# Sink layer of a decoder trunk: second queries by token tile, output weights split later, rotations of three operations

### What is the reference?

```python
def _rope(x, cos, sin):
    x1, x2 = xf[..., :half], xf[..., half:]
    return jnp.concatenate([x1 * c - x2 * s, x2 * c + x1 * s], axis=-1)

def _swa_mixer(x, w_in, sinks, w_out, cos, sin):      # 16 query heads, 2 key/value heads, 64 wide
    h = x @ w_in
    q = _rope(h[..., :nq].reshape(bsz, S, 16, 64), cos, sin)
    k = _rope(h[..., nq:nq + nkv].reshape(bsz, S, 2, 64), cos, sin)
    v = h[..., nq + nkv:].reshape(bsz, S, 2, 64)
    # window of 128; softmax over the keys and one sink logit per head
    o, _ = _banded_attention(q, k, v, 127, sinks)
    return o.reshape(bsz, S, nq) @ w_out
```

### Which lines change?

- A rotation takes three operations in place of five: one multiplication of all columns with the cosines, one of the swapped halves with a table that holds the signed sines (-s, s), one sum. This holds for every rotation, those of the dilated layer too.
- The first queries are transposed only after the first token tile of the second queries has been projected. The four units of the second queries run by token tile: all four for tile 0, then all four for tile 1. The logits of steps 0 and 1 are put between the second and third unit of tile 1.
- VectorE rotates the second queries in two places: tile 0 ahead of the first scores, tile 1 after `normalize(1)`. The result goes to a buffer of its own (`q1t`). Their transposes come after `tr(1)` and `av(0)`.
- The output units are split later. VectorE splits up to unit 9 ahead of the first queries' rotation (before: up to unit 11), up to unit 11 ahead of the rotation of tile 0 of the second queries, unit 12 ahead of the first scores, and units 13, 14 and 15 in steps 2, 3 and 4 (before: all up to 15 ahead of the first scores). ScalarE splits units 12 and 13 ahead of the first exponentials and 14 and 15 in steps 1 and 2.

```diff
@@ constants
-("cq", 64), ("sq", 64), ("nsq", 64), ("ck", 64), ("sk", 64), ("nsk", 64),
+("cq", 64), ("rq", 128), ("ck", 64), ("rk", 128),
@@ buffers
+        q1t = qT[:, 2].rearrange("p c s -> p (c s)").rearrange("p (t n) -> p t n", t=NT)
@@ ScalarE, swa
-                to(u0, 12)
+                to(u0, 10)
                 copy_t("swa", i, "kv", 0, 0)
-                to(u0, 15)
+                to(u0, 12)
                 copy_t("swa", i, "q", 0, 0)
-                to(u0, 16)
+                to(u0, 14)
                 exps(0)
                 for s in range(STEPS):
                     if s + 1 < STEPS:
                         exps(s + 1)
+                    evacuate(s)
                     if s == 1:
                         copy_t("swa", i, "q", 1, 0)
-                    evacuate(s)
                     if s == 4:
                         half_out(0)
+                    if 1 <= s <= 2:
+                        to(u0, 14 + s)
                     if s >= 6:
                         to(u0, 11 + s)
@@ VectorE, rotate
-                for w in range(2):
-                    dve.tensor_tensor(a[:, :, w, :], v[:, :, w, :], c, ALU.mult)
-                dve.tensor_tensor(b[:, :, 0, :], v[:, :, 1, :], ns, ALU.mult)
-                own(dve.tensor_tensor(b[:, :, 1, :], v[:, :, 0, :], s, ALU.mult))
+                dve.tensor_tensor(ra[:, 0:n * HD].rearrange("p (g d) -> p g d", d=32), v.rearrange("p (g d) -> p g d", d=32), c, ALU.mult)
+                own(dve.tensor_tensor(rb[:, 0:n * HD].rearrange("p (h w d) -> p h w d", w=2, d=32),
+                                      v.rearrange("p (h w d) -> p h w d", w=2, d=32)[:, :, ::-1, :], r, ALU.mult))
                 for d in dst:
                     ins = dve.tensor_tensor(d, ra[...], rb[...], ALU.add)
@@ VectorE, swa
                 def second_q(t):
-                    dve.wait_ge(w_used, ends["q", i, 1, 0])
-                    rotate([qk[:, t, :]...], bank_of("swa", "q", 1) + t, 8, ("cq", "sq", "nsq"), t)
+                    if t == 0:
+                        dve.wait_ge(acc_ready.sem, acc_ready.at("q", i))
+                    else:
+                        dve.wait_ge(w_used, ends["q", i, 1, 0])
+                    rotate([q1t[:, t, :]...], bank_of("swa", "q", 1) + t, 8, ("cq", "rq"), t)
                 to(u0, 8)
                 tokens("swa", "kv", i, 0, 0)
+                to(u0, 10)
+                tokens("swa", "q", i, 0, 0)
                 to(u0, 12)
-                tokens("swa", "q", i, 0, 0)
-                to(u0, 16)
+                second_q(0)
+                to(u0, 13)
                 scores(0)
                 scores(1)
                 for s in range(STEPS):
                     normalize(s)
                     if s == 5:
                         half_out(0)
+                    if s == 1:
+                        second_q(1)
+                        dve.sem_inc(tok_done.sem, 1)
                     if s + 2 < STEPS:
                         scores(s + 2)
-                    if s == 0:
-                        second_q(0)
-                        second_q(1)
-                        dve.sem_inc(tok_done.sem, 1)
+                    if 2 <= s <= 4:
+                        to(u0, 12 + s)
@@ TensorE, swa
-                run(q0[3:4] + q1[0:2], False)
-                head_t("swa", i, "q", 0, 0)
-                run(q1[2:3], False)
-                pe.wait_ge(th_done.sem, th_done.at("q", i, 0, 0))
-                z(0)
-                z(1)
-                run(q1[3:4], False)
+                run(q0[3:4], False)
+
+                def first_steps(t, n):
+                    if (t, n) == (1, 0):
+                        head_t("swa", i, "q", 0, 0)
+                    if (t, n) == (1, 2):
+                        pe.wait_ge(th_done.sem, th_done.at("q", i, 0, 0))
+                        z(0)
+                        z(1)
+                run(q1, True, y=(3,), before=first_steps)
                 for s in range(STEPS):
                     if s == 2:
                         pe.wait_ge(th_done.sem, th_done.at("q", i, 1, 0))
                     if s + 2 < STEPS:
                         z(s + 2)
-                    if s == 1:
-                        head_t("swa", i, "q", 1, 0)
                     tr(s)
                     if s:
                         av(s - 1)
+                    if s == 1:
+                        head_t("swa", i, "q", 1, 0)
```

More of the change, by code:

```diff
@@ L55 @@
 for _name, _n in (("ident", P), ("lower", P), ("ones", P), ("kill", 2 * P), ("swa", 3 * P),
-                  ("dil", 2 * DW), ("cq", 64), ("sq", 64), ("nsq", 64), ("ck", 64), ("sk", 64), ("nsk", 64),
+                  ("dil", 2 * DW), ("cq", 64), ("rq", 128), ("ck", 64), ("rk", 128),
                   ("sink", 16)):
@@ L335, in build_program @@
                     t_ready.note("kv", i, 0, 0), t_ready.note("q", i, 0, 0)
+                    acc_ready.note("q", i)
                     for s in range(STEPS):
-                        if s == 1:
-                            t_ready.note("q", i, 1, 0)
                         if s == STEPS - 1:
@@ L342, in build_program @@
                         t_ready.note("e", i, s), eT_done.note(i, s)
+                        if s == 1:
+                            t_ready.note("q", i, 1, 0)
                     acc_ready.note("o", i, 1)
@@ L640, in half_out @@
                     act.activation(xh[:, 4 * hh:4 * hh + 4], swa_o(hh), ACT.Copy).then_inc(th_done.sem, 1)
+                to(u0, 10)
+                copy_t("swa", i, "kv", 0, 0)
                 to(u0, 12)
-                copy_t("swa", i, "kv", 0, 0)
-                to(u0, 15)
                 copy_t("swa", i, "q", 0, 0)
-                to(u0, 16)
+                to(u0, 14)
                 exps(0)
@@ L879, in rotate @@
             def rotate(dst, bank, n, cs, t):
[L881 to L884, removed]
-                for w in range(2):
-                    dve.tensor_tensor(a[:, :, w, :], v[:, :, w, :], c, ALU.mult)
-                dve.tensor_tensor(b[:, :, 0, :], v[:, :, 1, :], ns, ALU.mult)
-                own(dve.tensor_tensor(b[:, :, 1, :], v[:, :, 0, :], s, ALU.mult))
+                c = const(cs[0])[:, t * 32:(t + 1) * 32].unsqueeze(1).broadcast_to((P, 2 * n, 32))
+                r = const(cs[1])[:, t * HD:(t + 1) * HD].rearrange("p (w d) -> p w d", w=2).unsqueeze(1).broadcast_to((P, n, 2, 32))
+                v = ps[:, bank, 0:n * HD]
+                dve.tensor_tensor(ra[:, 0:n * HD].rearrange("p (g d) -> p g d", d=32), v.rearrange("p (g d) -> p g d", d=32), c, ALU.mult)
+                own(dve.tensor_tensor(rb[:, 0:n * HD].rearrange("p (h w d) -> p h w d", w=2, d=32),
+                                      v.rearrange("p (h w d) -> p h w d", w=2, d=32)[:, :, ::-1, :], r, ALU.mult))
                 for d in dst:
@@ L907, in tokens @@
                             d = kvt[:, t, :].rearrange("p (h w d) -> p h w d", h=2, w=2)
-                            rotate([d[:, :, 0, :], d[:, :, 1, :]], pair + t, 2, ("ck", "sk", "nsk"), t)
+                            rotate([d[:, :, 0, :], d[:, :, 1, :]], pair + t, 2, ("ck", "rk"), t)
                         else:
                             rotate([qk[:, t, :].rearrange("p (h d) -> p h d", d=HD)], pair + t, 8,
-                                   ("cq", "sq", "nsq") if what == "q" else ("ck", "sk", "nsk"), t)
+                                   ("cq", "rq") if what == "q" else ("ck", "rk"), t)
                     if kind == "sb":
@@ L1000, in second_q @@
                 def second_q(t):
-                    dve.wait_ge(w_used, ends["q", i, 1, 0])
-                    rotate([qk[:, t, :].rearrange("p (h d) -> p h d", d=HD)], bank_of("swa", "q", 1) + t, 8, ("cq", "sq", "nsq"), t)
+                    if t == 0:
+                        dve.wait_ge(acc_ready.sem, acc_ready.at("q", i))
+                    else:
+                        dve.wait_ge(w_used, ends["q", i, 1, 0])
+                    rotate([q1t[:, t, :].rearrange("p (h d) -> p h d", d=HD)], bank_of("swa", "q", 1) + t, 8, ("cq", "rq"), t)
                 def half_out(hh):
@@ L1240, in head_t @@
                 pair = head_bank(kind, what, hh)
+                src = kvt if what == "kv" else q1t if (kind, hh) == ("swa", 1) else qk
                 for t in range(NT):
-                    ins = transposes((kvt if what == "kv" else qk)[:, t, :], 2 if what == "kv" else 4, pair + t, t)
+                    ins = transposes(src[:, t, :], 2 if what == "kv" else 4, pair + t, t)
                 ins.then_inc(t_ready.sem, 1)
@@ L1550, in constants @@
     rows = lambda m: np.concatenate([m[0:P], m[P:S]], 1)
-    for name, m in (("cq", c * HD ** -0.5), ("sq", s * HD ** -0.5), ("nsq", -s * HD ** -0.5), ("ck", c), ("sk", s), ("nsk", -s)):
+    for name, m in (("cq", c * HD ** -0.5), ("rq", np.concatenate([-s, s], 1) * HD ** -0.5), ("ck", c), ("rk", np.concatenate([-s, s], 1))):
         put(name, rows(m))
```

### What did one profiled run look like?

How to read it: one execution, slowest core, us unless ns; L and a number is a source line. 1 busy time by engine, 2 the same in 40 slices (tenths; PEclk the granted TensorE clock), 3 DMA queues, 4 the chain that set the end, 5 groups by cost and what they waited for, 6 DMA issues and landing times.

```text
span 2261.4 us, 26415 instructions
## 1 busy us (share of the span) xinstructions
PE 2225.7 (98%) x10756; PEld 1825.0 (81%) x10756; DVE 1328.7 (59%) x1658; ACT 1084.7 (48%) x1340; POOL 18.1 (1%) x53
## 2 busy tenths in 40 slices
PE   8999999999999899999999999999999999999999
PEld 6888878888888678888888878878887888888887
DVE  5446575456545864556556766765556545666545
ACT  5444564445444654445444453454445444565433
POOL 0000000000000000000000000000000000000000
PEclk9999999999999999999999999999999999999999
DMA  8564546555654356547564544536565654546553
GB/s 290 185 189 149 173 134 207 189 187 186 209 182 149 131 175 204 177 145 235 178 207 137 184 141 136 189 113 222 177 195 173 214 189 155 168 149 204 176 187 109
DMA packets 212937, 401.45 MB, mean 178 GB/s; under 512 B 12368, under 2 KB 30928, under 8 KB 212688
## 3 DMA queue, kind: packets, MB, share of 16 engines
q1 hardware_dynamic: 212816, 399.76, 54.0%
HBM read 398.66 MB, written 1.05 MB: 177 GB/s over the span
## 4 chain that ended last, share of the span: by engine, by line
PE 89%; DVE 5%; ACT 2%; DMA 2%; issue 1%; POOL 0%; SPq 0%; ACTq 0%; DVEq 0%; POOLq 0%
PE ps L1102 26%; PE ps L1103 25%; PE ps L1104 25%; PE ps L1145 4%; DVE wl L771 2%; PE ps L1210 1%; PE ps L1209 1%; PE ps L1208 1%; ACT wh L499 1%; DMA raw<-in_ffn_w_in 1%; DMA raw<-in_ple_w_gate 1%; PE ps L1326 1%; PE ps L1429 1%; PE ps L1345 1%; DMA raw<-in_swa_w_out 0%
## 5 line engine op out<-in xcount | busy, mean ns | idle before, releaser
L771 DVE TENSOR_TENSOR wl<-raw,wh 128x1024 fp32r<-128x1024 f32 x730 | 867.1, 1222 | 479.8 <-ACT wh L499 475.1
L499 ACT ACTIVATE wh<-raw 128x1024 fp32r<-128x1024 f32 x730 | 752.6, 1058 | 595.1 <-PE ps L1104 416.0
L1102 PE MATMUL ps<-wh,xh 128*128 128x512 f32 x2064 | 813.0, 394 | 4.7 <-DVE xl L778 4.7
L1104 PE MATMUL ps<-wh,xl 128*128 128x512 f32 x2064 | 803.5, 389 | 0.0
L1103 PE MATMUL ps<-wl,xh 128*128 128x512 f32 x2064 | 803.2, 389 | 0.0
L1102 PEld LDWEIGHTS ps<-wh,xh 128*128 128x128 f32 x2064 | 388.7, 188 | 86.1 <-DVE xl L778 6.4
L1104 PEld LDWEIGHTS ps<-wh,xl 128*128 128x128 f32 x2064 | 388.3, 188 | 81.3
L1103 PEld LDWEIGHTS ps<-wl,xh 128*128 128x128 f32 x2064 | 388.8, 188 | 76.6
L1102 PE MATMUL ps<-wh,hth 128*128 128x512 f32 x736 | 289.1, 393 | 2.0 <-DVE htl L784 2.0
L1104 PE MATMUL ps<-wh,htl 128*128 128x512 f32 x736 | 286.8, 390 | 0.0
L1103 PE MATMUL ps<-wl,hth 128*128 128x512 f32 x736 | 286.5, 389 | 0.0
(11 more groups left out here) (109 smaller groups left out, 1118.4 us busy)
## 6 DMA issues: line engine op xcount, KB each, us to landing
raw<-in_ffn_w_in SPq DMA_DIRECT2D x352, 512.0 KB, 4.7
raw<-in_ffn_w_out SPq DMA_DIRECT2D x176, 512.0 KB, 4.4
raw<-in_dil_w_in SPq DMA_DIRECT2D x72, 512.0 KB, 4.4
raw<-in_sb_w_in SPq DMA_DIRECT2D x48, 512.0 KB, 4.6
raw<-in_ple_w_gate SPq DMA_DIRECT2D x32, 512.0 KB, 4.8
raw<-in_sb_w_out SPq DMA_DIRECT2D x16, 512.0 KB, 5.0
gb<-in_ln_g SPq DMA_DIRECT2D x12, 512.0 KB, 6.0
gb<-in_ln_b SPq DMA_DIRECT2D x12, 512.0 KB, 6.6
```

The costliest lines, as they stand in the source:

```text
L499: act.activation(wh[:, u % RING, :], raw[:, u % RAWS, :], ACT.Copy).then_inc(hi_done, 1)
L771: dve.tensor_tensor(wl[:, u % RING, :], raw[:, u % RAWS, :], wh[:, u % RING, :].bitcast(F32), ALU.subtract).then_inc(lo_done, 1)
L1102: pe.matmul(out_, a_h, b_h, start=start, stop=False)
L1104: return pe.matmul(out_, a_l, b_h, start=False, stop=stop)
```

### How fast was the old version?

| | |
|---|---|
| time, median of 3 runs | 2264.76 us (2262.39 to 2268.1) |
| the profiled execution's own time | 2263.29 us |
| its span in the profile | 2261.4 us |
| TensorE busy | 2225.7 us (98%) |
| TensorE weight loads busy | 1825.0 us (81%) |
| VectorE busy | 1328.7 us (59%) |
| ScalarE busy | 1084.7 us (48%) |
| mean granted TensorE clock | 0.998 |
| DMA | 401.45 MB, 178 GB/s |
| chain that ended last | TensorE 89%, VectorE 5%, ScalarE 2%, DMA 2%, issue 1% |

### Did it help?

New time over old: 0.9963, so close to no change.

| | before | changed |
|---|---|---|
| time, median of 6 runs | 2264.03 us (2262.39 to 2268.1) | 2256.95 us (2256.68 to 2257.6) |
| the profiled execution's own time | 2263.29 us | 2257.6 us |
| its span in the profile | 2261.4 us | 2255.5 us |
| TensorE busy | 2225.7 us | 2223.3 us (99%) |
| VectorE busy, instructions | 1328.7 us, 1658 | 1324.5 us, 1598 |

The changed kernel takes 0.9963 of the time before (95% interval 0.9953 to 0.9973): 7.1 us, or 0.37%, faster.

What follows compares the result with a forecast made beforehand. The prediction took TensorE (98% busy) to bound the kernel; step 4 about 8 us earlier, less 3.5 for splits, plus 0.3 for keys, gave about 5 us: 2259.7 us, between 2256.0 and 2264.0 us.

Steps and rivals of the forecast that it cites:

- TensorE's idle and slow time in the sink layer: Whole kernel: TensorE, 98% busy, bounds it, so the change earns only where TensorE stood idle or slow in the sink layer.
- The first wait, 4.94 us: Before the first queries' transposes in the sink layer: goes entirely, with steps 0 and 1 beginning about 6 us earlier.
- about 1 us of slow clock: Sink layer, behind TensorE's wait for the first queries: about 1 us of slow clock goes with that wait.
- the shorter rotation of keys: Sink layer: the shorter rotation of the keys adds 0.3 us to the gain.
- Another 2 us: Early steps: one tile, about 2.1 us, rotated in place of two, and a warmer clock; step 4 about 8 us earlier.
- The give-back of 3.5 us: Steps 2 to 4: splits of units 13 to 15 on VectorE, working without a gap, cost 3.50 us.
- The sum: Sink layer: 8 - 3.5 + 0.3, about 5 us gained; the rest of the layer just shifts.
- the stated range: Whole kernel's time: between 2256.0 and 2264.0 us, around a predicted 2259.7 us.
- within 0.3%: Whole kernel: time differs by no more than 0.3%; chance 0.66, against 0.28 for faster and 0.06 for slower.
- The way to be slower: Steps 2 to 5: splits on ScalarE and VectorE idle TensorE, its clock falls; near 2268 us, slower with chance 0.06.

### Why the time fell by 7 us, where 5 us and no clear difference were forecast

The main cause: in the kernel before, TensorE stood idle twice in the sink layer for VectorE's rotations (4.94 and 3.36 us), and after each its granted clock fell to the lower of its two levels (0.50 over the 2.5 us from the first transposes on, 0.53 over 3 us from the second). Before the first rotation VectorE had to split two output weight units (write the low parts of their numbers), and the first of them had not arrived: ScalarE, which rounds it ahead of the split, waited 4.37 us for its transfer. The change removes the first wait by rotating the first queries ahead of these splits, and most of the second by projecting the second queries by token tile, so that one tile is rotated before the steps begin. The sink layer's mixer went from 89.62 to 83.07 us, 6.55 of the 7.1 us. With the splits put back in their old places the mixer takes 89.21 us; with the second queries projected by unit again (each weight unit with both token tiles in turn) it takes 86.74 us; with rotations of five operations it takes 83.65 us. These losses, 6.14, 3.67 and 0.58 us, add up to 10.39 and not to 6.55 us. Each was measured with the rest of the change in place, and the first two bring slow stretches into steps that ran at the full clock in the kernel before (at half the clock, the logits of step 3 take 1.66 us in the first and those of step 5 take 1.65 us in the second, where 0.93 is usual), so they are no shares of the gain.

As a sum, from positions within the mixer: step 4 began 9.80 us earlier, and 3.26 us of that were given back by the transposes of step 5; everything behind shifted as it was.

Point by point:

- **That the change earns only TensorE's idle and slow time in the sink layer** was right. The dilated layer's mixer took 288.71 us before and 288.70 us after, although its 24 rotations lost two operations each; VectorE's busy time fell by 4.2 us in the whole kernel and most of that bought nothing.
- **The first wait, 4.94 us and "about 1 us of slow clock", together about 6 us:** the wait was right and went entirely. Its slow clock was undersized. From the first queries' transposes to the logits of step 0, with the same work between them, TensorE took 5.18 us before and 3.71 us after, 1.47 us less; filling both waits of the kernel before with products that nobody reads took 1.43 us off the same stretch. Step 0 came 6.82 us earlier, 0.26 us of it by the shorter rotation of keys, for which 0.3 us was forecast.
- **Another 2 us from rotating one tile (about 2.1 us) in place of two and from a warmer clock, so that step 4 begins about 8 us earlier:** this is the step that failed, by size, and in it the slow clock behind the second wait. As the tile alone was put at 2.1 us, the 2 us left almost nothing for the clock, though the profile showed transposes of 1.95 us and a granted clock of 0.74. From the logits of step 0 to those of step 4 TensorE took 15.52 us before and 12.54 us after, 2.98 us less. With both waits filled, the clock alone gave 1.15 us of that. The waits gave the other 1.83 us: the one for the rotations fell from 3.36 to 0.31 us, 2.04 us by the tile (with both tiles rotated within the steps the wait was 2.35 us) and the rest by shorter rotations and by transposes and a product that now run ahead of it, and waits of 1.18 us for ScalarE's copy and 0.22 us for a division came to light. Step 4 came 9.80 us earlier and not about 8.
- **The give-back of 3.5 us for three splits in steps 2 to 4** was nearly right: 3.26 us. With the splits moved out of these steps on both engines the transposes of step 5 came 3.25 us earlier. The engine named, VectorE, was only part of the story: with VectorE's splits alone moved, 2.3 us came back by then, and VectorE waited for the exponentials of ScalarE, which had two splits of its own there. Nor did VectorE work there "without a gap" in the kernel before: it waited 1.22 us ahead of the scores of step 4.
- **The sum.** Forecast were 8 - 3.5 + 0.3 = 4.8 us; measured in the mixer 9.80 - 3.26 = 6.54 us (the keys are within the 9.80). Of the missing 1.7 us the slow clock is about 1.6 us (1.47 where 1 was counted, and 1.15 where almost nothing was), the smaller give-back 0.2 us, and the rest cancels to 0.1 us. The measured time lies in the stated range, 0.95 us above its lower end. That it fell outside the likeliest case, "within 0.3%", is only in part explained by this: the mixer's 6.55 us are 0.29% of the time before, the measured 0.37% has an interval of 0.27 to 0.47%, and it takes the unexplained 0.5 us to pass 0.3%.
- **The way to be slower, in which splits within the steps let the clock fall,** did not come about: with TensorE waiting 1.2 to 1.4 us in each of three steps, the granted clock stayed at 1.00. The danger was near, though. With the second queries by unit a wait of 2.35 us and one of 1.17 us stood within 4.6 us, and the clock was 0.50 over the next five.

About 0.5 us of the 7.1 stays unexplained; it is less than the scatter of the other stages between executions.

On the clock, the Trainium skill, "TensorE: Matmul & The Clock Gate", section "What's actually happening", states that a gate passes either all or half of the pulses, 2.4 or 1.2 GHz, by how busy the array has been, and nothing in between. The traces agree: the eight transposes take 1.03 to 1.09 us or 1.95 to 1.97 us, and logits 0.93 or 1.66 us. The middling clocks of a stretch are means over both levels: of the five microseconds at 0.71 in the kernel before, the first half has 0.93 and the second, in which TensorE works again, 0.50.

### What carries over to other kernels?

Price a wait of TensorE as the wait and the slow stretch behind it: here 8.3 us of waits came with 2.6 us of slow clock, and that part can be measured by itself with products that nobody reads. Ask of each piece of background work (here, weights split for later) which program-order queue it stands in, and move it to where that engine is idle, on every engine that has a share in it: taken off VectorE's chain alone, the splits left ScalarE's as the limit. Ask too whether what it works on has arrived: behind a transfer that is not there yet, everything later in the queue waits as well (4.37 us here). Fewer operations on an engine that nobody waits for earn nothing (288.71 and 288.70 us).

### What did the runs show of the hardware that was not expected?

- Merging two operations of 256 columns into one of 512 saves little on VectorE. Two multiplications of 256 columns, 0.41 us each, start 0.33 us apart; one of 512 takes 0.69 us and the next starts 0.60 us after it. A tile's rotation fell only from 2.17 us (753.11 to 755.28) to 2.05 us (746.44 to 748.49) for two operations fewer. The Trainium skill, "VectorE: DVE Perf Modes", section "The TRN2 errata — SBUF-src ops pay a fixed extra latency per instruction", states (N + 151) / 0.96 ns for a float32 addition, 691 ns for 512 columns; the trace agrees with 0.69 us for the rotation's sum. By that formula two operations fewer would be an estimated 0.31 us less; here neighbouring operations overlap and 0.12 us came off.
- Reading the two halves of each head in swapped order (a reversed step in the PSUM operand) costs nothing: 0.68 us beside 0.69 us for the straight one.
- Pauses of nearly the same length had different sequels for the clock. With pauses of 1.18 to 1.36 us in each of three steps (2.82 us busy of 5) the granted clock stayed at 1.00. With a pause of 2.35 us and one of 1.17 us within 4.6 us (1.97 us busy of 5) it was 0.50 over the next five, and with pauses of 1.41 and 0.54 us, 0.88 us of transposes between them, the logits behind took 1.66 us in place of 0.93. What makes the difference was not measured.
